# The last down product of every feed-forward, tile by tile instead of block by block

**Profile.** The page is one execution under the profiler, slowest core; times in us unless marked ns, Lnnn a source line. Parts: engine busy times, 40 slices in busy tenths (PEclk is TensorE's granted clock), DMA queues, the critical chain, the costliest instruction groups (busy, mean ns, idle before and its releaser), DMA issues.

```text
span 3039.5 us, 33999 instructions
## 1 busy us (share of the span) xinstructions
PE 2931.4 (96%) x14657; PEld 2428.8 (80%) x14657; DVE 1353.9 (45%) x1894; ACT 1022.4 (34%) x1324; POOL 77.4 (3%) x91
## 2 busy tenths in 40 slices
PE   7999999899999989999999999999999999999997
PEld 7878777787877878888876888888888886788886
DVE  4345246734623673323456443334433364644334
ACT  4322333432233333222445422224222254542222
POOL 0010000000000000000100000000000000000000
PEclk9999999899999999999999999999999999999999
DMA  5222112221221213222530323222322351223222
GB/s 210 72 97 78 62 57 82 96 82 70 79 88 37 89 60 115 97 97 97 100 102 25 111 97 111 97 97 97 109 100 97 111 99 56 79 88 111 97 97 83
DMA packets 41174, 275.89 MB, mean 91 GB/s; under 512 B 5492, under 2 KB 5682, under 8 KB 9792
## 3 DMA queue, kind: packets, MB, share of 16 engines
q1 hardware_dynamic: 35920, 254.82, 24.6%
q0 software_dynamic: 4288, 15.22, 2.5%
q10 hardware_dynamic: 816, 3.67, 0.3%
HBM read 269.50 MB, written 2.10 MB: 89 GB/s over the span
## 4 chain that ended last, share of the span: by engine, by line
PE 90%; DVE 5%; ACT 3%; issue 1%; DMA 1%; DVEq 0%; ACTq 0%
PE G L381 15%; PE G L382 15%; PE G L383 15%; PE G L393 11%; PE G L395 11%; PE G L394 11%; PE A L665 1%; PE A L882 1%; DVE w_lo L1477 1%; PE A L566 1%; PE A L904 1%; PE A L892 1%; PE A L680 1%; DMA x<-in_x 1%; PE A L655 1%
## 5 line engine op out<-in xcount | busy, mean ns | idle before, releaser
L381 PE MATMUL G<-xT_hi,w_hi 128*128 128x512 f32 (+1 forms) x2368 | 881.2, 372 | 16.3 <-DVE xT_lo L1518 6.0
L1477 DVE TENSOR_TENSOR w_lo<-raw,w_hi 128x2048 fp32r<-128x2048 f32 (+1 forms) x234 | 533.0, 2278 | 795.6 <-ACT w_hi L986 795.2
L383 PE MATMUL G<-xT_hi,w_lo 128*128 128x512 f32 (+1 forms) x2368 | 870.4, 368 | 0.0
L382 PE MATMUL G<-xT_lo,w_hi 128*128 128x512 f32 (+1 forms) x2368 | 869.9, 367 | 0.0
L986 ACT ACTIVATE w_hi<-raw 128x2048 fp32r<-128x2048 f32 (+1 forms) x234 | 443.7, 1896 | 963.2 <-PE G L395 523.1
L381 PEld LDWEIGHTS G<-xT_hi,w_hi 128*128 128x128 f32 x2368 | 449.1, 190 | 88.9 <-DVE xT_lo L1518 6.8
L383 PEld LDWEIGHTS G<-xT_hi,w_lo 128*128 128x128 f32 x2368 | 448.9, 190 | 73.2
L382 PEld LDWEIGHTS G<-xT_lo,w_hi 128*128 128x128 f32 x2368 | 449.5, 190 | 68.6
L393 PE MATMUL G<-w_hi,h_hi 128*128 128x512 f32 x704 | 274.6, 390 | 0.0
L395 PE MATMUL G<-w_hi,h_lo 128*128 128x512 f32 x704 | 274.0, 389 | 0.0
L394 PE MATMUL G<-w_lo,h_hi 128*128 128x512 f32 x704 | 273.9, 389 | 0.0
(11 more groups left out here) (287 smaller groups left out, 2963.0 us busy)
## 6 DMA issues: line engine op xcount, KB each, us to landing
raw<-in_stream SPq DMA_DIRECT2D x240, 1024.0 KB, 4.8
lnr<-in_ln_rows POOLq DMA_DIRECT2D x6, 1024.0 KB, 5.2
row<-in_rows POOLq DMA_DIRECT2D x6, 512.0 KB, 7.2
x<-in_x ACTq DMA_DIRECT2D x1, 2048.0 KB, 18.4
out<-x SPq DMA_DIRECT2D x4, 512.0 KB, 2.6
shift_t<-work POOLq DMA_DIRECT2D x32, 62.0 KB, 16.3
cst<-in_const ACTq DMA_DIRECT2D x1, 1474.0 KB, 22.9
cst<-in_const POOLq DMA_DIRECT2D x1, 1472.0 KB, 7.4
```

Of the source, the lines that this page charges most:

```text
L381: mm(o, a, hi[:, c, at:at + n], start=start and own_start, stop=False, **k)
L382: mm(o, a, lo[:, c, at:at + n], start=False, stop=False, **k)
L383: return mm(o, wl[:, col:col + P], hi[:, c, at:at + n], start=False, stop=stop, **k)
L1477: tt(w_lo[:, s, 0:nk, :], raw[:, r, 0:nk, :], w_hi[:, s, 0:nk, :].bitcast(F32), ALU.subtract).then_inc(lo_done, 1)
```

**Starting point.**

- median of 3 runs: 3036.1 us (3034.57 to 3037.15)
- profiled execution: time: 3041.3 us
- profiled execution: span, first to last instruction: 3039.5 us
- mean granted TensorE clock: 0.99
- TensorE, VectorE, ScalarE busy: 2931.4, 1353.9, 1022.4 us
- data read from HBM: 269.5 MB

**Computes.**

```python
def swiglu(x, w_gate, w_up, w_down):
    return (jax.nn.silu(x @ w_gate) * (x @ w_up)) @ w_down

x = layer_norm(ALPHA * x + 0.5 * swiglu(x, ffn1_w_gate[l], ffn1_w_up[l], ffn1_w_down[l]), ln_g[l, 0], ln_b[l, 0])
...
x = layer_norm(ALPHA * x + 0.5 * swiglu(x, ffn2_w_gate[l], ffn2_w_up[l], ffn2_w_down[l]), ln_g[l, 2], ln_b[l, 2])
```

**Patch.** The table of the order is replaced; nothing else. It holds for all four feed-forwards.

```diff
-            FF_ORDER = ((0, 0, 0, 4), (0, 1, 0, 4), (0, 2, 0, 4), (0, 3, 0, 4), (1, 0, 0, 4), (2, 0, 0, 2), (1, 1, 0, 4),
-                        (2, 1, 0, 2), (1, 2, 0, 4), (1, 3, 0, 2), (1, 3, 2, 4), (2, 2, 0, 2), (2, 3, 0, 2))
+            FF_ORDER = ((0, 0, 0, 4), (0, 1, 0, 4), (1, 0, 0, 4), (2, 0, 0, 2), (1, 1, 0, 4), (2, 1, 0, 2), (0, 2, 0, 4),
+                        (1, 2, 0, 4), (2, 2, 0, 2), (0, 3, 0, 4), (1, 3, 0, 4), (2, 3, 0, 2))
```

**Predicted.** TensorE, busy 96% of the span, was taken as the bound. Terms 15.6 + 15.6 + 1.2 + 15.6 - 3.0 = +45.0 us gave 3086.3 for the profiled execution and 3081 us for the median, range 3069 to 3090.

**After the run.** The edit cost 1.5% of the run time.

The changed kernel takes 3080.9 us (median of 4 runs, 3079.8 to 3081.5), the kernel before 3036.5 us in the runs beside them: ratio 1.0146, 95% interval 1.0130 to 1.0162, so 44 us slower. The profiled execution took 3079.8 us with a span of 3078.0. TensorE, VectorE, ScalarE and GpSimd run as many instructions as before.

A forecast was written before the change was run, and what follows sets the result against it.

The forecast's parts named there:

- 1 and 2, A's release: Three feed-forwards: tiles complete earlier, but weight block A is released later, so the transposes start 11.5 us later each time.
- 3 and 4, behind the pause: After each of three pauses: block E's split waits for B and clock is lost, 4.1 us more, 15.6 in all.
- step 4: Behind each pause: clock at the low level, 16 transposes take 3.73 us instead of 1.97, twelve matmuls 4.34 instead of 2.6.
- 5, B and C: Blocks needed earlier: B's wait costs 1.2 us in layer 0's second and the last feed-forward; C just in time, 0.
- 6, the end: Last feed-forward, without block D or transposes: tile 3 starts 0.43 us after its last matmul, 3.0 us earlier.
- The rival without loss of clock: At the three pauses: they remain, but no clock is lost behind them; +34.5 us, 3071 us; chance 12%.
- the one of longer stretches: Behind the pauses: three restarts each lose 1.7 us more, all twelve matmuls are slow; +52, 3088 us; chance 17%.
- the faster one: Tiles 0 and 1 normalised once complete, D's split not holding ScalarE and VectorE; -3.5, 3032.6 us; chance 3%.

**Why the prediction was right.**

The forecast of 3081 met 3080.9. The mechanism was right, three pauses made by A's release; that the number met so closely is partly luck. By the steps:

*1 and 2, A's release.* Forecast: transposes 11.5 us later in each of three places. Measured: 12.44, 12.42 and 12.43 from start to start instead of 0.95, so 11.5 each. Each link was as worked out: D 0.50 after A's last matmul (0.51), tile 0 4.15 behind it (4.16), tile 1 3.19 later (3.2), the transposes 4.60 after that. Shown by the experiments to be A's release together with the place of D's split: with D behind the normalisations the wait goes, and with A released earlier it shrinks by as much.

*3 and 4, behind the pause.* Forecast 4.1 more in each place, measured 2.75, 2.46 and 3.07, in sum 4.0 us less. The chain was right (E waits for B, bank 3 for E: at full clock 12.10 against 12.1 worked out), and the clock was lost as forecast, but it came back sooner. The step that failed is the size taken in step 4 "by the row that is nearest": there nine matmuls run slowly and the twelve take 4.34; here only the first three did, one in the second place and four or five in the third. That row has no fixed price. The changed kernel runs the same twelve matmuls, at a place that the change doesn't touch, and in its trace they run at full pace from the second one on, 1097.79 - 1095.16 = 2.63 us:

```profile
1095.16 0.50 PE L393 MATMUL G<-w_hi,mixT_hi 128*128 128x512 f32 x1 [0.56 <-DVE mixT_lo L1573]
...
1097.79 0.39 PE L395 MATMUL G<-w_hi,mixT_lo 128*128 128x512 f32 x1
```

In the trace with D's split behind they take 3.94, and in the two with A released after 28 and 22 chunks 4.86, though in these four traces the matmuls ahead of them and the idle times between those agree within 0.02 (2.83, 2.65 and 0.56 us). The restarts at the transposes vary as well: with A released after 28 chunks, behind pauses of 7.99, 7.97 and 7.97 us and 16 transposes each, six, four and none of the matmuls ran slowly. So the pause and the work behind it do not by themselves set how many are slow; what does stays open.

*5, B and C.* B's wait was forecast at 1.2 in two places; between two matmuls it cost 1.36 less 0.23 = 1.13 in each, and the start after that came 0.11 late: 1.2. No wait for C appeared.

*6, the end.* Forecast 3.0 earlier, with B's 1.2 paid: the end itself got 4.2 shorter, so 3.0 are left. As an edit by itself the profile shows the same two parts.

The sum of the terms as measured is 3 x 11.5 + 8.3 + 1.2 - 3.0 = 41.0 us, 4 below the forecast. The medians differ by 44.4 in the runs made together, and by 42.8 against the 3038.1 that the kernel before took later in more runs; the two profiled executions differ by 38.5. So two to four microseconds of the agreement are luck, within the spread of this kernel, where single low-clock stretches of 3.4 us come in places that the change doesn't touch (the trace before has four such short stretches in the second half of the span, the one after has three besides those behind the pauses). The rival without loss of clock (3071) and the one of longer stretches (3088) both fell; the faster one failed at the point named: A was released after tile 0. Its price was too good as well: with the order of work that it asks for (D's split behind the normalisations) the time was 3039.5 and not 3032.6, in the main since bank 3 came 1.2 later in each place. The advice of the Trainium skill ("TensorE: Matmul & The Clock Gate", section "HAM oscillation — how this bites in real kernels"), given there for products with few rows that wait for transfers, is to run one output tile over all its contraction tiles before the next wait; it had no pause within the product to remove here, and the new order made three behind it.

**What to carry to other kernels.**

The order in which a product reads its blocks sets when their buffers come free, and what is queued behind that release on the other engines sets when results can be used: a result that is complete earlier helps only if its consumer is not standing, in program order, behind a wait for that buffer. So before reordering reads, find the last reader of each buffer and list what its refiller stands ahead of. Where nothing is refilled, as at the end of this kernel, a reordering that finishes tiles earlier can be a gain: 0.9984 (0.9976 to 0.9993) with B's wait avoided, while the order of the change itself was within the noise there (0.9992, 0.9983 to 1.0001).

**What the runs showed that was not expected.**

The clock's return. After 8.4 to 9.8 us of idling at the low level, 16 transposes ran at that level (3.67 us instead of 1.97), and then the clock was back after only one to five of the dense matmuls. In the trace before, sixteen transposes followed by 2.26 us of idling (from 539.98), and eight followed by 0.56 (from 1092.52), left the clock low for another 3.3 and 3.8 us of matmuls; but the second of these is the restart that took 2.63 to 4.86 us from trace to trace. In the third place with A released after 28 chunks the clock was back with nothing but the pause and the transposes ahead of it:

```profile
2469.88 3.50 PE L452 MATMUL A<-ident,x 128*128 128x128 f32 x16 [7.97 <-ACT x L1049]
2473.13 0.48 PE L393 MATMUL G<-w_hi,h_hi 128*128 128x512 f32 x1
2473.45 0.40 PE L394 MATMUL G<-w_lo,h_hi 128*128 128x512 f32 x1
```

So the return needed no dense matmul there. Whether the transposes helped it was not tried.

Also, pauses of 3.9 us between matmuls (A released after 22 chunks) cost the clock too, and it fell only when they were over: in the first of them it was still at 1.00, and at 0.52 in the transposes behind it.

```profile
1489.10:1493.00 3.90, 0.01 (x1) 0.00 (x0) 1.85 (x9) 2.33 (x4) 0.00 (x0) 1.00 1.09 68
1493.03:1496.50 3.47, 3.47 (x17) 3.47 (x18) 0.60 (x1) 2.29 (x5) 0.00 (x0) 0.52 0.95 181
```

In the three places the sixteen transposes took 3.58, 2.75 and 3.22 us.
